# Eight query, key and forget units moved from the recurrences into the block-product stage, and reloaded from DRAM

## What was changed

Four more pairs take two units of HGRN2 head 3 (`qa`, `fa`) and the `qb` and `kb` of mLSTM heads 1, 2 and 3. Their results are stored to DRAM beside the gates, and are loaded into the recurrences' own tiles when the head before the previous one has freed them; ScalarE and VectorE wait for the load where the unit's evacuation was. The value units now stand between stages of HGRN2 head 2 and of mLSTM heads 1 and 2, and the waits for values move to the stages that use them. The first unit behind the pairs gets a weight buffer of its own.

```diff
-PAIRS = 13
+KEPT = (("qa", 3), ("fa", 3), ("qb", 1), ("kb", 1), ("qb", 2), ("kb", 2), ("qb", 3), ("kb", 3))
+PAIR_UNITS = [("gt", (q // 8, q % 8)) for q in range(3, 29)] + list(KEPT)
+PAIRS = len(PAIR_UNITS) // 2
...
-    b_third = [0, 0.2, 0.38, 0.46, 0.6, 0.62, 0.75, 1]
+    b_first = [0.03, 0.3, 0.5, 0.7, 1]
+    b_value = [0.05, 0.3, 0.5, 0.55, 0.85]
+    b_third = [0, 0.2, 0.5, 0.55, 0.85]
...
-            out += groups(unit("feat", nm, h))
+            out += [("kept", nm, h)] if (nm, h) in KEPT else groups(unit("feat", nm, h))
...
+    def kept(names, h):
+        return [("keptload", nm, h) for nm in names if (nm, h) in KEPT]
...
-    items += value("ia", 1)
-    items += [("rec", "A", "prep", 2)] + merge(heads(a_names, 3), rec("A", 2, a_stages), a_at)
+    a_value = [0.02 + 0.075 * i for i in range(8)] + [0.7, 0.72, 0.8, 0.82, 0.9, 1]
+    items += [("rec", "A", "prep", 2)] + kept(a_names, 3) + \
+        merge(value("ia", 1) + heads(a_names, 3), rec("A", 2, a_stages), a_value)
...
-    items += [("rec", "B", "prep", 0)] + merge(heads(b_names, 1), rec("B", 0, b_stages), b_at)
-    items += [("rec", "B", "prep", 1)] + merge(heads(b_names, 2), rec("B", 1, b_stages), b_at)
-    items += value("vb", 1)
-    rec2 = rec("B", 2, b_stages)
-    items += [("rec", "B", "prep", 2)] + merge(heads(b_names[:2], 3), rec2[:7], b_third[:7])
+    items += [("rec", "B", "prep", 0)] + kept(b_names, 1) + merge(heads(b_names, 1), rec("B", 0, b_stages), b_at)
+    rec1, rec2 = rec("B", 1, b_stages), rec("B", 2, b_stages)
+    items += [("rec", "B", "prep", 1)] + kept(b_names, 2) + merge(heads(b_names, 2), rec1[:5], b_first)
+    items += [("rec", "B", "prep", 2)] + merge(value("vb", 1), rec1[5:] + rec2[:2], b_value)
+    items += kept(b_names, 3) + merge(heads(b_names, 3), rec2[2:7], b_third)
...
-    last = heads(b_names[2:], 3) + gates(0, 1, 2)
+    last = gates(0, 1, 2)
...
+            def kept_load(name, h):
+                if name[1] == "a" and h == 1:
...
+                elif name[1] == "a":
+                    sp.wait_ge(sem("a_gated"), h - 1)
...
+                elif h == 1:
+                    sp.wait_ge(sem("b_rows"), 1)
+                else:
+                    sp.wait_ge(sem("b_gated"), h - 1)
...
+                sp.dma_start(kept_tile(name, h), parked[8 * M_IT + KEPT.index((name, h))]) \
+                    .then_inc(sem(f"buffer_in{KEPT_IN[name[0]]}"), 16)
...
+            def kept(name, h):
+                k, x = KEPT_IN[name[0]], name[1]
+                act.wait_ge(sem(f"buffer_in{k}"), 16 * (len(kept_before(name, h)) + 1))
+                act.wait_ge(sem(x + "_proj"), 9 * h + 3 * {"q": 0, "f": 1, "k": 1, "g": 2, "o": 2}[name[0]])
+                if name in ("qa", "ga"):
+                    act.activation((ka if name == "qa" else sga)[:, h % 2, :], kept_tile(name, h), ACT.Sigmoid) \
+                        .then_inc(sem("a_proj"), 3)
+                else:
+                    act.nop().then_inc(sem(x + "_proj"), 3)
```

More of the change, by code:

```diff
@@ L85, with kept_before @@
 M_IT, GS = 4, 3
-PAIRS = 13
+KEPT = (("qa", 3), ("fa", 3), ("qb", 1), ("kb", 1), ("qb", 2), ("kb", 2), ("qb", 3), ("kb", 3))
+PAIR_UNITS = [("gt", (q // 8, q % 8)) for q in range(3, 29)] + list(KEPT)
+PAIRS = len(PAIR_UNITS) // 2
+PARKED = [8 * idx[0] + idx[1] if name == "gt" else 8 * M_IT + i - 26 for i, (name, idx) in enumerate(PAIR_UNITS)]
+KEPT_IN = {"q": 0, "f": 1, "k": 1, "g": 2, "o": 2}
+KEPT_N = [16 * sum(KEPT_IN[name[0]] == k for name, _ in KEPT) for k in range(3)]
+def kept_before(name, h):
+    return [u for u in KEPT[:KEPT.index((name, h))] if KEPT_IN[u[0][0]] == KEPT_IN[name[0]]]
 OPS_G, SUMS_G = 7 * PAIRS, 4 * PAIRS
@@ L203, in plan @@
     items.append(("rec", "A", "prepq", 0))
-    items += [("rec", "A", "prep", 0)] + merge(heads(a_names, 1), rec("A", 0, a_stages), a_at)
-    items += [("rec", "A", "prep", 1)] + merge(heads(a_names, 2), rec("A", 1, a_stages), a_at)
-    items += value("ia", 1)
-    items += [("rec", "A", "prep", 2)] + merge(heads(a_names, 3), rec("A", 2, a_stages), a_at)
+    items += [("rec", "A", "prep", 0)] + kept(a_names, 1) + merge(heads(a_names, 1), rec("A", 0, a_stages), a_at)
+    items += [("rec", "A", "prep", 1)] + kept(a_names, 2) + merge(heads(a_names, 2), rec("A", 1, a_stages), a_at)
+    a_value = [0.02 + 0.075 * i for i in range(8)] + [0.7, 0.72, 0.8, 0.82, 0.9, 1]
+    items += [("rec", "A", "prep", 2)] + kept(a_names, 3) + \
+        merge(value("ia", 1) + heads(a_names, 3), rec("A", 2, a_stages), a_value)
     items += [("rec", "A", "prep", 3)] + \
@@ L295 @@
 F_IN = V_IN[0] + 16 * VP, V_IN[1] + 16 * VP
-BUFFERS_IN = [16 * len(range(GS + k, 8 * M_IT, GS)) for k in range(GS)] + [16 * H, 16 * H, 32 * H]
+BUFFERS_IN = [KEPT_N[k] + 16 * len(range(GS + k, 8 * M_IT, GS)) for k in range(GS)] + [16 * H, 16 * H, 32 * H]
 SUMS_D = SUMS_G + 4 * VP
@@ L410, in build @@
             v_sums = sb(st, "v_sums", [P, 4, 512])
+        with ExitStack() as st:
+            sb(st, "pad_w", [P, 95232 // 4])
+            w_first = sb(st, "w_first", [P, 2, UNIT], F32R)
         with ExitStack() as st:
@@ L765, in made, with slot @@
             return EARLY[u, g][2] if (u, g) in EARLY else GROUPS[u] + g + 1
+        def slot(u):
+            return (w_first[:, 0, :], w_first[:, 1, :]) if u == LEAD else (w_hi[:, u % SLOTS, :], w_lo[:, u % SLOTS, :])
         def slot_free(u):
-            if LEAD <= u < LEAD + 2:
-                return sem("g_done"), 14 * PAIRS - 4 + 4 * (u - LEAD)
+            if u == LEAD + 1:
+                return sem("g_done"), 2 * max(n + 1 for n in range(OPS_G) if (n + 3) // 2 % 2 == u % SLOTS)
             return group_ready, max(made(u - 2, 2), GROUPS[u - 1]) if u == 2 else GROUPS[u - 1]
@@ L801, in g_value, with kept_tile @@
             return staging[:, 2 * (j % 2) + row, c0:c1]
+        def kept_tile(name, h):
+            return {"qa": qa, "fa": fa, "ga": ga, "qb": qb, "kb": kb, "ob": gb}[name][:, h % 2, :]
         def b_place(i):
@@ L890, in pair_load @@
                 for n in range(2):
-                    q = LEAD + 2 * j + n
                     sp.dma_start(dst[:, n, :].rearrange("p (k n) -> p k n", k=KT),
-                                 unit_source("feat", "gt", (q // 8, q % 8))).then_inc(done, 16)
+                                 unit_source("feat", *PAIR_UNITS[2 * j + n])).then_inc(done, 16)
             def gates_store(q, place, parity):
@@ L901, in pair_store @@
                 for n in range(2):
-                    gates_store(LEAD + 2 * j + n, 2 * (j % 2) + n, j % 2)
+                    gates_store(PARKED[2 * j + n], 2 * (j % 2) + n, j % 2)
             def pairs():
@@ L920, in pairs @@
                 pair_store(PAIRS - 1)
+            def kept_load(name, h):
+                if name[1] == "a" and h == 1:
+                    sp.wait_ge(sem("conv_done"), FT)
+                    sp.wait_ge(sem("ends_turned"), 1)
+                elif name[1] == "a":
+                    sp.wait_ge(sem("a_gated"), h - 1)
+                    if name == "ga":
+                        sp.wait_ge(sem("a_stored"), 16 * (h - 1))
+                elif h == 1:
+                    sp.wait_ge(sem("b_rows"), 1)
+                else:
+                    sp.wait_ge(sem("b_gated"), h - 1)
+                    if name == "ob":
+                        sp.wait_ge(sem("b_stored"), 16 * (h - 1))
+                if name[1] == "b":
+                    sp.wait_ge(sem("a_proj"), 9 * H)
+                for last, g in kept_before(name, h)[-1:]:
+                    order = ("qa", "fa", "ga") if last[1] == "a" else ("qb", "kb", "ob")
+                    sp.wait_ge(sem(last[1] + "_proj"), 9 * g + 3 * order.index(last) + 3)
+                sp.dma_start(kept_tile(name, h), parked[8 * M_IT + KEPT.index((name, h))]) \
+                    .then_inc(sem(f"buffer_in{KEPT_IN[name[0]]}"), 16)
             nxt = 2
             for it in ITEMS:
+                if it[0] == "keptload":
+                    if it[1:] == KEPT[0]:
+                        for parity in range(2):
+                            sp.wait_ge(sem(f"gates_stored{parity}"), 16 * (PAIRS + 3 * (1 - parity)))
+                    kept_load(it[1], it[2])
                 if it[0] == "pairs":
@@ L1171, in w_tile, with feat_mm @@
                 return w[:, s, :].rearrange("p (k n) -> p k n", k=nk)[:, k, c0:c1]
-            def feat_mm(s, g, ks, src_hi, src_lo, nk=KT, col=0, out=None):
+            def feat_mm(u, g, ks, src_hi, src_lo, nk=KT, col=0, out=None):
                 c0, c1 = CH[g]
                 out = acc[:, g, :] if out is None else out
+                hi, lo = [w.rearrange("p (k n) -> p k n", k=nk) for w in slot(u)]
                 for k in ks:
-                    mm = product(out[:, 0:c1 - c0], w_tile(w_hi, s, k, col, col + P, nk),
-                                 w_tile(w_lo, s, k, col, col + P, nk),
+                    mm = product(out[:, 0:c1 - c0], hi[:, k, col:col + P], lo[:, k, col:col + P],
```

(53 more changed lines are left out.)

## The computation

```python
proj = h @ w_in
(qa, fa, ia, ga, qb, kb, vb, ob, igb, fgb, bc, cc, xc, ad, gd, gates) = jnp.split(proj, _split_points(), axis=-1)
forget = lb + (1.0 - lb) * jax.nn.sigmoid(fa.astype(f32))
q_a = jax.nn.silu(qa.astype(f32)).reshape(bt, t, H_A, DK_A)
v_a = ia.astype(f32).reshape(bt, t, H_A, DV_A)
o_a, s_hgrn_new = hgrn2_recurrence(q_a, k_a, v_a, log_fa, s_hgrn.astype(f32))
q_b = qb.astype(f32).reshape(bt, t, H_B, DK_B) * (DK_B ** -0.5)
h_b, c_new, n_new, m_new = mlstm_recurrence(q_b, k_b, v_b, i_pre, log_fb, ...)
o_b = (jax.nn.sigmoid(ob.astype(f32)) * head_rms_norm(h_b, norm_mlstm, H_B).reshape(bt, t, HV_B)).astype(h.dtype)
gate = jax.nn.sigmoid(gates.reshape(bt, t, N_BRANCH, D_MODEL))
```

## The kernel as it stood

| what | value |
|---|---|
| time, median of 3 (lowest to highest) | 2180.22 us (2179.7 to 2180.59) |
| the profiled execution's own time, and its span | 2176.39 us, 2174.6 us |
| TensorE matmul busy | 2151.3 us, 99% |
| VectorE, ScalarE, GpSimd busy | 57%, 32%, 51% |
| DMA | 239.89 MB, mean 110 GB/s |

### Profiler output for the unedited kernel

How to read it: one execution, slowest core, us unless ns; L and a number is a source line. 1 busy time by engine, 2 the same in 40 slices (tenths; PEclk the granted TensorE clock), 3 DMA queues, 4 the chain that set the end, 5 groups by cost and what they waited for, 6 DMA issues and landing times. The chain is left out here.

```text
span 2174.6 us, 34482 instructions
## 1 busy us (share of the span) xinstructions
PE 2151.3 (99%) x13883; PEld 2035.9 (94%) x13883; DVE 1243.4 (57%) x1855; ACT 696.5 (32%) x1152; POOL 1103.8 (51%) x1329
## 2 busy tenths in 40 slices
PE   8999999999999999999999999999999999999998
PEld 7999999999999999999999999889999998888877
DVE  8522221799755435543453365658566667788775
ACT  5444442333231111242222121335333333333332
POOL 4444443778442333232234454710556658789880
PEclk9999999999999999999999999999999999999999
DMA  5233332121221121132242555323354446644432
GB/s 188 91 100 101 100 101 84 40 59 50 64 90 47 34 61 53 43 86 82 81 132 96 189 177 180 128 73 109 121 174 151 135 152 225 209 134 130 142 117 83
DMA packets 212787, 239.89 MB, mean 110 GB/s; under 512 B 14434, under 2 KB 156838, under 8 KB 212619
## 3 DMA queue, kind: packets, MB, share of 16 engines
q1 hardware_dynamic: 209745, 227.38, 33.0%
q0 software_dynamic: 2304, 8.91, 1.1%
q10 hardware_dynamic: 578, 1.38, 0.2%
HBM read 169.37 MB, written 68.64 MB: 109 GB/s over the span
## 5 line engine op out<-in xcount | busy, mean ns | idle before, releaser
L2202 POOL TENSOR_TENSOR w_lo<-w_raw,w_hi 128x256 fp32r<-128x256 f32 x490 | 380.6, 806 | 413.6 <-ACT w_hi L1719 413.0
L1166 PE MATMUL acc<-h_hi,w_hi 128*128 128x368 f32 (+2 forms) x1696 | 552.5, 326 | 0.5 <-issue 0.5
L1168 PE MATMUL acc<-h_hi,w_lo 128*128 128x368 f32 (+2 forms) x1696 | 546.5, 322 | 0.0
L1167 PE MATMUL acc<-h_lo,w_hi 128*128 128x368 f32 (+2 forms) x1696 | 546.0, 322 | 0.0
L1166 PEld LDWEIGHTS acc<-h_hi,w_hi 128*128 128x128 f32 x1696 | 318.5, 188 | 5.3 <-issue 4.0
L1167 PEld LDWEIGHTS acc<-h_lo,w_hi 128*128 128x128 f32 x1696 | 318.7, 188 | 0.0
L1168 PEld LDWEIGHTS acc<-h_hi,w_lo 128*128 128x128 f32 x1696 | 318.5, 188 | 0.0
L1719 ACT ACTIVATE w_hi<-w_raw 128x1024 fp32r<-128x1024 f32 (+2 forms) x162 | 141.5, 875 | 341.3 <-PE acc L1168 215.2
L2202 POOL TENSOR_TENSOR w_lo<-w_sum,w_hi 128x256 fp32r<-128x256 f32 x156 | 125.9, 832 | 134.0 <-ACT w_hi L1719 129.0
L1166 PE MATMUL pz<-t_op,w_hi 128*128 128x272 f32 x648 | 186.7, 288 | 0.3 <-POOL w_lo L2202 0.3
L1167 PE MATMUL pz<-t_op,w_hi 128*128 128x272 f32 x648 | 186.7, 288 | 0.0
(11 more groups left out here) (509 smaller groups left out, 4914.9 us busy)
## 6 DMA issues: line engine op xcount, KB each, us to landing
w_raw<-in_w_in SPq DMA_DIRECT2D x70, 512.0 KB, 4.1
a_raw<-down_operands SPq DMA_DIRECT2D x49, 512.0 KB, 3.8
gate_values<-staging SPq DMA_DIRECT2D x29, 544.0 KB, 3.7
gsig<-gate_values SPq DMA_DIRECT2D x29, 544.0 KB, 3.6
down_operands<-v_sums SPq DMA_DIRECT2D x14, 1024.0 KB, 4.4
w_raw<-in_w_up SPq DMA_DIRECT2D x18, 512.0 KB, 5.1
b_raw<-branch_outputs POOLq DMA_DIRECT2D x16, 544.0 KB, 5.5
w_raw<-in_w_branch SPq DMA_DIRECT2D x16, 512.0 KB, 4.7
```

The lines of the kernel that those rows point to most:

```text
L1166: pe.matmul(out, lh, rh, start=first, stop=False, skip_group_check=more)
L1167: pe.matmul(out, lh, rl, start=False, stop=False, skip_group_check=more)
L1168: return pe.matmul(out, ll, rh, start=False, stop=last, skip_group_check=more)
L2202: return pool.tensor_tensor(out, x, y, op)
```

## A guess before measuring

TensorE was taken as the bound wherever the change acts; 24 us of new waits less 10.5 us of saved products gave some 13 us more, a little less for overlap: 2191 us, range 2178 to 2202.

## On the chip

The kernel now needs 1.7% more time.

The changed kernel takes 2215.61 us (2214.59 to 2219.97 in four runs) against 2180.23 us before: a ratio of 1.0171, 95% interval [1.0158, 1.0184]. That is 35 us more, where 11 were forecast; the time lies above the range. The profiled execution is the one of 2219.97 us, with a span of 2218.1 us.

What follows compares the result with a forecast made beforehand.

Steps and rivals of the forecast that it cites:

- The products: Paired stage: a pair by block products takes 21.0 us against 23.6 for two units; four more pairs save 10.5 us.
- The mLSTM heads 0 to 2: mLSTM recurrences: thinned filling leaves TensorE waiting about 14 us in head 0, 4 in head 1, 3 in head 2.
- the loads have time: Claim that the loads have time, beside room on ScalarE, VectorE and GpSimd in both stages; no size given.
- a wait was priced by its length alone: Recurrences: the forecast summed idle microseconds of TensorE to 24 us, with no term for its clock.
- the three longest waits of the forecast: mLSTM: 4.8 us for head 0's weighted scores, 7 for its norm chain, about 4 for head 1's reloads on ScalarE.
- HGRN2 head 2 was put at 3 us: HGRN2 head 2: norm and gate now lie three halves apart, estimated to cost 3 us.
- 24 us of waiting: Recurrences: sum of the forecast waits, 14, 4 and 3 us in mLSTM heads 0 to 2 and 3 in HGRN2 head 2.
- I take off a little because waits overlap: Whole sum: some 13 us more, lowered a little for overlapping waits; the amount is not stated separately.
- The other side: Recurrences: chains start earlier, value units cover the rest, the 10.5 us stay saved, about 2170 us; chance of faster 0.12.

## Review

### Why the prediction had the side right and the size wrong

The main cause of the measured outcome, 2215.6 us against 2180.2: the eight units were the filling of the recurrences, the matmuls laid between the stages of a head's chain, and without them TensorE, which had waited 1.9 us there, waits for chains over VectorE, ScalarE and GpSimd. With 5.8 us that, by the trace, come from the new order of the other units, these waits are 38.2 us; behind the long ones TensorE works at half clock, which costs 13.6 us more in the traced execution (busy time times the missing half). The block products give back 10.3 us. With the fillings of mLSTM heads 0 and 1 put back, and two of the four new pairs kept, their waits and the lower clock there were gone and the kernel took 2197.5 us; with the units of the two heads 3 put back instead, the wait of 5.2 us in HGRN2 head 2 was gone, those of mLSTM heads 0 and 1 stayed, and it took 2209.5 us.

- **The products, forecast at -10.5 us: right.** Four more pairs took 84.3 us in the trace, for units of 94.6 us. Both kinds of matmul kept the pace that the profile before shows.
- **The mLSTM heads 0 to 2, forecast at 14 + 4 + 3 = 21 us of waiting: right.** The trace has 15.2 us in head 0 (6.8, 1.6, 6.7), 5.7 us in head 1 (4.7, 1.0) and about 3 us in head 2. The way to it, chain lengths from VectorE's timeline set against the filling left, held. That ScalarE waits in order for the reloads was foreseen for head 1; it reached head 0 as well, and "the loads have time" did not hold: ScalarE stood 12.2 and 17.7 us for them. With that wait moved behind the output unit's evacuation, the wait before the last turn fell from 6.8 to 3.5 us in head 0, and in head 1 from 4.7 us to nothing. So about 3 of head 0's 15.2 us were the reload, and that the size fits so closely is in part luck: the chain alone left 12.3 us.
- **The step that failed: a wait was priced by its length alone.** The forecast added up idle microseconds; its sum held nothing for TensorE's clock. The trace shows it at 0.50 (1.2 GHz) behind each of the five long waits, in four of them from within the wait, until 3 to 12 us behind its end: 13.6 us in all. With dummy products in these waits the clock read 1.00 throughout the recurrences and the kernel became 6 us faster (8 us by the ratios) though it did more. The Trainium skill, in "TensorE: Matmul & The Clock Gate", Part 1, says that the idle state is 1.2 GHz and that activity releases the throttle to 2.4 GHz; this trace agrees, with 0.50 and 1.00. The profile before shows 1.00 in nearly every stretch, since TensorE hardly ever stood still, but it did hold a price: one wait of 3.2 us far behind the recurrences, and the clock around it (from:to, us, busy us of TensorE (matmuls), clock, DMA):

```profile
1827.22 0.80 PE L1166 MATMUL acc<-w_hi,a_op 128*128 128x512 f32 x1 [3.24 <-POOL w_lo L2202]
```

```profile
1824.00:1826.00 2.00, 0.00 (x0) 1.00 1.01 367
1826.00:1828.00 2.00, 0.78 (x2) 0.51 0.96 371
1828.00:1830.00 2.00, 2.00 (x7) 0.50 1.03 387
1830.00:1832.00 2.00, 2.00 (x6) 0.50 0.90 263
1832.00:1834.00 2.00, 2.00 (x8) 0.78 0.37 142
```

  Busy time times (1 - clock) gives 2.8 us here, nearly as much as the wait itself. At that price the three longest waits of the forecast (4.8, 7 and 4 us) would have added some 8 us, an estimate from this one wait.
- **Two waits were mis-sized.** HGRN2 head 2 was put at 3 us, for its norm, and has 7.1: the norm's wait is 1.6 us, and 5.2 us come before the state stage, where ScalarE's copy of the turned keys stands behind a weight split that waits for GpSimd. The 5.8 us before the first branch product were not in the sum. There the last filling shrank from 24 halves to 18, as the output unit of mLSTM head 3 moved forward, and GpSimd's splits of the branch inputs, in order behind the norm of head 3, began at 1207.5 us with 12.8 us of work and 2.8 us of weight split between, while TensorE was through its gates at 1217.3 us. That this order is the cause is read from the trace; no run put the unit back. In place of 24 us of waiting there were 36.
- **"I take off a little because waits overlap": wrong.** In the traces of five kernels, waits, lower clock, dummies and saved products add up to the extra time from the kernel's first units to a point far behind the branch products, within 1.1 us.
- **The other side (value units cover the rest, about 2170 us): no.** The value units did cover what lay over them, the norm and gate of mLSTM head 1. Heads 0 and 1 had one unit each, and there the waits are.

One figure needs care: 13.6 us for the lower clock is that of the traced execution, the slowest of the changed kernel's four (2219.97 us, mean granted clock 0.988). The other three show 0.990 and took 4 to 5.4 us less. By this the lower clock cost them about 9 us, an estimate: 0.002 of 2216 us is 4.4 us. With it the sum is 36 + 9 - 10 = 35 us, the 35 us of the medians; and of these 9 us the kernel with dummies, whose waits and dummies are together 2.1 us longer than the waits they replace, could win some 7, where its median won 6.1. What stays open is why the clock differs between executions of one kernel.

### What to carry to other kernels

Where one engine is full because its work is laid over another chain's waits, taking work off it pays only where no chain depends on that work as cover: compare the length of each chain with the filling that is left, head by head, before counting the saving. Price a wait of TensorE by its length and by the work at half clock behind it; here 36 us of new waits carried 14 us of the latter in the traced execution. Look for such a wait in the profile before, wherever in the kernel it stands, to get the price. A wait placed on an engine that works in order delays everything behind it, so a wait for a reload belongs behind the work that doesn't need the tile.

### What the runs showed of the hardware that was not expected

After a wait of 5.2 us the granted clock stayed at 0.50 from about 902 to 915 us, although TensorE was busy from 903.5 us on; behind a wait of 6.8 us it was back after about 5 us of work, and behind the wait of 5.8 us after about 3 us. One and the same wait of 3.2 us, before the first `acc<-w_hi,a_op`, was followed by 5.7 us of work at 0.50 in the kernel before and by 3.4 us in the changed one. The length of a wait did not tell what the clock behind it cost.

Executions of one kernel differ in it too, and in time with it: the kernel in which ScalarE's waits for the reloads were moved behind other work took 2206.99, 2210.17, 2212.67 and 2217.8 us in its four executions, at mean granted clocks of 0.992, 0.990, 0.988 and 0.987. And dummy products of 27.9 us, put into waits, made a kernel 6 us faster.
